# Both FFN openings of a two-layer kernel reordered, with products added at the second norm

### What does this kernel compute?

```python
# first layer (the middle of it left out)
x = x + gate1 * (merged @ w_out)
hffn = modulate(rmsnorm(x, g_norm2), shift2, scale2)
a, u = jnp.split(hffn @ w_ffn_in, 2, axis=-1)
x = x + gate2 * ((jax.nn.silu(a) * u) @ w_ffn_out)
x = rmsnorm(x, g_final)
# second layer (the middle of it left out)
x = x + mix @ w_out
h = rmsnorm_2(x, norm_ffn)
x = x + (jax.nn.silu(h @ w_ffn_gate) * (h @ w_ffn_up)) @ w_ffn_down
return rmsnorm_2(x, norm_final)
```

### Which lines change?

For the first FFN, the four differences are emitted in one block behind the second norm, low parts one difference later, in place of being spread over the side-by-side products; the high part of the fourth stands before the SiLU of one of the first products, the low part behind it. Six products that nobody reads are added at the second norm. For both FFNs the low parts of the first u rows are put off behind the second Strassen product, and weight quarters are prepared one item further ahead during the opening. For the second FFN, the low parts of the first two weight halves are taken out of the split and emitted between the evictions of the output projection, and the first difference is emitted at that projection's end.

```diff
         self.emit("split", n)
+        if not j.get("late"):
+            self.part_low(n)
+
+    def part_low(self, n):
+        j = self.jobs[n]
+        if j.get("late"):
+            self.emit("split_low", n)
         self.n_lo[j["lo"] + " w"] = self.n_lo.get(j["lo"] + " w", 0) + 1
...
     def combine_first(tag):
...
         for what, i in (("combo", 1), ("combo_high", 1), ("combo", 2), ("combo_high", 2), ("combo_low", 1),
                         ("combo", 3), ("combo_high", 3), ("combo_low", 2), ("combo_low", 3), ("combo", 4)):
-            combine_step(tag, what, i)
-
-    def combine_last(tag):
-        combine_step(tag, "combo_high", 4)
-        combine_step(tag, "combo_low", 4)
+            if (tag, what, i) != ("b", "combo", 1):
+                combine_step(tag, what, i)
 
     def norm2():
         p.flush()
+        emit("warm_n2", 6)
         factor("n2")
...
         if "a" in FAST:
-            p.fore.append(turns(setup2(), combine("a")))
-        else:
-            p.fore.append(setup2())
+            combine_first("a")
+        p.fore.append(setup2())
...
     def ffn(tag, x, wa, wu, u0, wd, lo):
-        held = []
+        held, open_rows = [], []
+
+        def close_rows():
+            for key, t in open_rows:
+                p.split_low(*key, "dve")
+                emit("ffn_u_low", tag, t)
+            open_rows.clear()
...
                     which_, t_, key_, n_ = held.pop(0)
+                    if which_ == "a" and t_ == int(tag == "a"):
+                        combine_step(tag, "combo_high", 4)
                     if which_ == "u":
-                        p.split(*key_, "dve")
+                        p.split_high(*key_)
+                        open_rows.append((key_, t_))
                     p.of["ffn_" + which_, tag, t_] = n_
                     emit("ffn_" + which_, tag, t_, n_)
                     give(("gemm", n_, 0))
-                    if (which_, *key_) == ("a", ("fb", 0), 1):
-                        combine_last(tag)
+                    if which_ == "a" and t_ == int(tag == "a"):
+                        combine_step(tag, "combo_low", 4)
...
-                        if state["next"] > i + (3 if m in (1, 2, 4, 5) else 2) or not p.done(len(p.units) - 6):
+                        if state["next"] > i + (4 if i < len(lead) and not lot else 3 if m in (1, 2, 4, 5) else 2) or not p.done(len(p.units) - 6):
...
                         product(i, *item)
+                        if item == (groups[0], 2):
+                            close_rows()
...
-                        p.job(b, half, au_job(which, f0 + t, (("f" + tag, lot), t), trio), x=x, lo=lo)
+                        p.job(b, half, au_job(which, f0 + t, (("f" + tag, lot), t), trio), x=x, lo=lo, late=tag == "b" and trio is not None)
                 if tag in FAST and lot == 0 and f2 == 0:
-                    stage(3 if tag == "a" else 1)
+                    stage(1.5 if tag == "a" else 1)
...
                         emit("out2_low", g)
+                    if f in (4, 6):
+                        p.part_low(n + 2)
+                    if f == KT - 1:
+                        combine_step("b", "combo", 1)
...
+            def warm_n2(n):
+                zb = free(pe, ("gemm", of["ffn_a", "a", 0], 0))
+                for _ in range(n):
+                    T.matmul(zb[:, :], MEAN[D], SQ[:, :], start=True, stop=True)
...
+            def split_low(n):
+                j = jobs[n]
+                src, hi, lo = weights(j)
+                ve.wait_ge("w_hi", j["hi"])
+                V.tensor_tensor(lo, src, hi, ALU.subtract).then_inc(s["w_lo_dve"], 1)
...
                 V.tensor_tensor(tt[:, :], gb[:, :], tt[:, :], ALU.mult).then_inc(empty(("gemm", n, 0)), 1)
-                emptied(ve, ("gemm", n, 0))
-                low(*fkey(tag, t), tt[:, :])
+
+            def ffn_u_low(tag, t):
+                emptied(ve, of_job("ffn_u", tag, t))
+                low(*fkey(tag, t), TMP[t % 4][:, :])
```

More of the change, by code:

```diff
@@ L657, in setup2 @@
             emit("bias_copy", hh)
[L659 to L680, removed]
     def combine_step(tag, what, i):
@@ L2059, in av @@
                 t.then_inc(s["av"], 1)
-            mine = {"cb": cb, "warm": warm, "n1_sum": n1_sum, "first": first, "k": job_k, "mult": mult, "sbvt": sbvt, "sbz": sbz, "sbt": sbt,
+            mine = {"cb": cb, "warm": warm, "warm_n2": warm_n2, "n1_sum": n1_sum, "first": first, "k": job_k, "mult": mult, "sbvt": sbvt, "sbz": sbz, "sbt": sbt,
                     "sbo": sbo, "rvt": rvt, "rs": rs, "rvv": rvv, "rsum": rsum, "gsum": gsum, "rt3": rt3_,
@@ L2112, in split @@
                 j = jobs[n]
[L2113 to L2116, removed]
+                if j["lo"] == "dve" and not j.get("late"):
+                    split_low(n)
+            def split_low(n):
[3 more added lines that the diff above has]
+                V.tensor_tensor(lo, src, hi, ALU.subtract).then_inc(s["w_lo_dve"], 1)
             def ada(n, half):
@@ L2586, in y @@
                     t.then_inc(s["v_y"] if f < KT - 1 else empty("n5"), 1)
-            mine = {"setup": setup, "setup_late": setup_late, "x_square": x_square, "split": split, "ada": ada, "mod1": mod1, "xr": xr,
+            mine = {"setup": setup, "setup_late": setup_late, "x_square": x_square, "split": split, "split_low": split_low, "ada": ada, "mod1": mod1, "xr": xr,
                     "sbz": sbz, "sbr": sbr, "sbvt": sbvt, "sbw": sbw, "proj_sb": proj_sb, "rot": rot, "rs": rs,
@@ L2591, in vector @@
                     "n2_low": n2_low, "combo": combo, "combo_low": combo_low, "sum": sum_, "quad_low": quad_low, "sums_end": sums_end,
-                    "part": part, "row_mult": row_mult, "row_low": row_low, "ffn_a": ffn_a, "ffn_u": ffn_u, "down": down, "m1": m1, "square": square, "x3": x3, "bias": bias, "fm": fm,
+                    "part": part, "row_mult": row_mult, "row_low": row_low, "ffn_a": ffn_a, "ffn_u": ffn_u, "ffn_u_low": ffn_u_low, "down": down, "m1": m1, "square": square, "x3": x3, "bias": bias, "fm": fm,
                     "gate": gate, "wit": wit, "score": score, "limit": limit, "best": best, "chosen": chosen, "gc": gc, "gd": gd,
```

### What did one profiled run look like?

The page is one execution under the profiler, slowest core; times in us unless marked ns, Lnnn a source line. Parts: engine busy times, 40 slices in busy tenths (PEclk is TensorE's granted clock), DMA queues, the critical chain, the costliest instruction groups (busy, mean ns, idle before and its releaser), DMA issues.

```text
span 1813.0 us, 25371 instructions
## 1 busy us (share of the span) xinstructions
PE 1776.7 (98%) x9948; PEld 1471.1 (81%) x9948; DVE 962.0 (53%) x1600; ACT 804.5 (44%) x1355; POOL 794.8 (44%) x607
## 2 busy tenths in 40 slices
PE   9999999999999999999999999999999999999997
PEld 7777778878788777877998899777776789889986
DVE  6567641443251303437664565648777676635754
ACT  6555541223232323435552354535456555424542
POOL 6434345555364534432540353144556237505740
PEclk9999999999999999998999999999999999999999
DMA  9321224544443222333333233423221213342332
GB/s 362 110 71 48 70 70 136 179 140 162 140 140 116 70 74 98 126 100 74 125 100 111 84 103 97 122 91 105 71 93 59 69 49 99 97 131 70 112 94 76
DMA packets 158872, 192.12 MB, mean 106 GB/s; under 512 B 10345, under 2 KB 141689, under 8 KB 158370
## 3 DMA queue, kind: packets, MB, share of 16 engines
q1 hardware_dynamic: 156898, 181.77, 31.0%
q0 software_dynamic: 1104, 5.24, 1.1%
q10 hardware_dynamic: 752, 3.49, 0.5%
HBM read 188.37 MB, written 4.72 MB: 107 GB/s over the span
## 4 chain that ended last, share of the span: by engine, by line
PE 89%; DVE 6%; ACT 3%; issue 2%; POOL 0%; DVEq 0%; ACTq 0%
PE bank L1799 18%; PE bank L1804 18%; PE bank L1801 18%; PE bank L1831 7%; PE bank L1833 6%; PE bank L1829 6%; PE bank L1908 2%; DVE wl L2322 1%; PE bank L1842 1%; PE bank_pair L1801 1%; PE bank_pair L1804 1%; PE bank_pair L1799 1%; PE bank_pair L1858 1%; DVE left L2159 1%; PE bank L1878 1%
## 5 line engine op out<-in xcount | busy, mean ns | idle before, releaser
L1799 PE MATMUL bank<-hH,wh 128*128 128x512 f32 x1040 | 426.8, 410 | 7.5 <-ACT tmps L2868 4.5
L3023 POOL TENSOR_TENSOR wl<-stg,wh 128x512 fp32r<-128x512 f32 x150 | 202.6, 1351 | 474.6 <-ACT wh L2632 474.5
L1804 PE MATMUL bank<-hL,wh 128*128 128x512 f32 x1040 | 408.1, 392 | 0.0
L1801 PE MATMUL bank<-hH,wl 128*128 128x512 f32 x1040 | 407.8, 392 | 0.0
L2632 ACT ACTIVATE wh<-stg 128x1024 fp32r<-128x1024 f32 (+2 forms) x222 | 216.6, 978 | 215.5 <-PE bank L1804 166.2
L3079 POOL TENSOR_TENSOR wl<-stg,wh 128x512 fp32r<-128x512 f32 x120 | 166.1, 1392 | 198.8 <-ACT wh L2821 198.7
L1799 PEld LDWEIGHTS bank<-hH,wh 128*128 128x128 f32 x1040 | 196.6, 189 | 65.4 <-issue 23.3
L1804 PEld LDWEIGHTS bank<-hL,wh 128*128 128x128 f32 x1040 | 196.4, 189 | 42.8 <-DVE hL L2275 0.3
L1801 PEld LDWEIGHTS bank<-hH,wl 128*128 128x128 f32 x1040 | 196.9, 189 | 39.2 <-issue 2.6
L3024 POOL TENSOR_TENSOR wl<-stg,wh 128x512 fp32r<-128x512 f32 x150 | 204.9, 1366 | 0.0
L2116 DVE TENSOR_TENSOR wl<-stg,wh 128x768 fp32r<-128x768 f32 (+2 forms) x72 | 75.9, 1059 | 66.2 <-ACT wh L2632 65.8
(11 more groups left out here) (393 smaller groups left out, 4057.8 us busy)
## 6 DMA issues: line engine op xcount, KB each, us to landing
stg<-in_w_in SPq DMA_DIRECT2D x54, 1024.0 KB, 5.2
stg<-in_w_ada_t SPq DMA_DIRECT2D x48, 512.0 KB, 4.7
stg<-in_w_ffn_in SPq DMA_DIRECT2D x22, 1024.0 KB, 5.1
stg<-in_w_ffn_gate SPq DMA_DIRECT2D x11, 1024.0 KB, 5.3
stg<-in_w_ffn_up SPq DMA_DIRECT2D x11, 1024.0 KB, 5.3
stg<-in_w_proj_ret SPq DMA_DIRECT2D x8, 1024.0 KB, 5.1
stg<-in_w_out SPq DMA_DIRECT2D x8, 1024.0 KB, 5.2
stg<-in_w_ffn_out SPq DMA_DIRECT2D x8, 768.0 KB, 4.7
```

The source lines that it names most:

```text
L1799: T.matmul(ps, wh, xh, start=j["first"] and k == 0, stop=False)
L1801: T.matmul(ps, wl, xh, start=False, stop=False)
L1804: t = T.matmul(ps, wh, xl, start=False, stop=j["stop"] and last)
L3023: G.tensor_tensor(lo[:, 0:h, :], src[:, 0:h, :], hi[:, 0:h, :], ALU.subtract)
```

### What were the times without the change?

| | |
|---|---|
| median of 3 runs | 1815.92 us (1814.25 to 1818.2) |
| the profiled execution, its own time | 1814.77 us |
| its span in the profile | 1813.0 us |
| TensorE matmul busy | 1776.7 us (98%) |
| VectorE, ScalarE, GpSimd busy | 962.0, 804.5, 794.8 us |
| chain that ended last | PE 89%, DVE 6%, ACT 3%, issue 2% |
| granted TensorE clock, mean | 0.994 |

### What did the forecast say?

TensorE, busy 98% of the span, was taken as the bound, with only its idle time and low clock at two openings to win. Gains of 6.5 and 4 us summed to 10.5 us: 1815.9 to about 1805.4 us, range 1801.5 to 1811.

### Did it help?

Run time went down by 0.9%.

| | before | whole change | ratio (95% interval) |
|---|---|---|---|
| first measurement, median | 1817.06 us | 1800.45 us (1800.28 to 1803.78) | 0.991 (0.9898 to 0.9922) |
| measured again, beside new runs of before | 1816.01 us | 1804.65 us (1802.39 to 1805.54) | 0.9935 (0.9917 to 0.9953) |
| profiled execution, time / span | 1814.77 / 1813.0 us | 1803.78 / 1802.0 us | |

The kernel is faster, by 16.6 us in the first measurement and by 11.4 us in the second. The start of the program, where no instruction is changed, differs from run to run: the first matmul of the first norm's sum began at 9.6 us in the profile of before, at 10.8 us in the first of after and at 13.5 to 13.8 us in others, and all that follows is shifted by it (the second norm's sum begins 799.2 to 799.5 us behind it in every trace).

What follows compares the result with a forecast made beforehand.

Steps and rivals of the forecast that it cites:

- the sum: Both FFN openings: 6.5 us counted at the first and 4 us at the second, 10.5 us in all.
- prices that the rows give: Profile rows at both openings: TensorE waits of 4.5, 3.0, 1.2 and 2.5 us; low-clock losses of 3.0, 2.3 and 1.5 us.
- TensorE's idle time in the two openings, and the low clock behind it, is all there is to win: Both FFN openings: TensorE is busy 98% of the span and no product is removed, so only these can be given back.
- The 4.5 us wait for the SiLU goes: First FFN opening: TensorE's 4.5 us wait for the bank that ScalarE's SiLU frees was to disappear.
- If the added products hold the clock, the three products end near 832 us and TensorE waits 2.5 us for the next weight's low part: First FFN opening: low part due about 835 us; the 2.5 us wait costs back most of the clock's 3.0 us.
- The first opening gives 6.5 us of 9.8 us: First FFN opening: 6.5 us counted of 9.8 us, allowing for a new 2.5 us wait for the next weight's low part.
- The second opening gives 4 us: Second FFN opening: 2.5 us of waiting and 1.5 us of low clock, counted as 4 us with the evictions' 1.2 us.
- The rows' low parts are put off, so the first quarter sum is ready in time: Second FFN opening: with the fourth difference rounded before the SiLU too, this was to give back 2.5 and 1.5 us.
- Everything behind keeps the shift: After the openings: all later work is bound by TensorE and keeps the gain, 10.5 us in sum.
- The range from 1801.5 us: Whole kernel: 1805.4 us predicted, range 1801.5 to 1811 us; chance of faster 0.88, within 0.2% 0.08, slower 0.04.

### Why was the prediction right in direction, and too small in its sum?

The main cause of the gain: with the four differences and the SiLU ahead of the work that waits, and the first rows' low parts behind it, TensorE no longer stands still between its plain products and its first Strassen products. From the second norm to the first Strassen product of the first FFN it takes 31.2 us instead of 38.9 us, and from the second FFN's first product to its first down product 143.5 us instead of 150.1 us; this is 14.2 us, and the whole from the second norm to the end is 12.4 to 14.7 us shorter in two traces. The first opening changed alone took 7.1 us off the median, the second alone 4.2 us, together 11.3 us, beside 11.4 us for the whole change measured again.

The step that failed is the sum, 6.5 us for the first opening and 4 us for the second. The traces have 7.7 and 6.3 to 6.5 us. It took off 3.3 and 1.2 us from prices that the rows give. Of the 3.3 us only 2.1 us were paid, and not as the wait that was forecast; the 1.2 us were not paid at all, and about 1 us came on top behind the second opening. It also added up prices that are not independent. Which of the edits at an opening gave how much was tried for the added products and the late rows alone.

- *TensorE's idle time in the two openings, and the low clock behind it, is all there is to win: right.* No product was taken out, and the change at the first opening alone (1809.64 against 1816.73 us) and at the second alone (1812.53 us) each gave a part.
- *The 4.5 us wait for the SiLU goes: right.* It was no price by itself, though. With the second opening alone changed, TensorE's clock was higher behind the norm and this wait was 5.6 us instead; the fourth product began 31.1 us behind the norm's sum either way. VectorE and ScalarE set that time, and the low clock behind the norm was hidden in it. In the changed kernel that product begins 25.5 us behind the sum.
- *If the added products hold the clock, the three products end near 832 us and TensorE waits 2.5 us for the next weight's low part: wrong in place, nearly right in what it comes to.* The low part ended at 835.95 us, about as said. But the added products are twelve matmuls and ran for 4.75 us, past the norm's 3.0 us of idle time; the real products began 7.4 us behind the norm's sum instead of 5.8 us, and ended when the low part came: the time of the wait was spent at the norm. Without the added products the three products began 1.5 us sooner, took 1.4 us longer and ended at the same low part, 25.7 us behind the norm's sum in both kernels. The stretch is 31.2 us too, and the time 1804.76 us, against 1804.65 us with them in the second measurement (1800.45 us in the first; the stretches decide here). The Trainium skill ("TensorE: Matmul & The Clock Gate", What's actually happening) has two levels, 1.2 and 2.4 GHz, with activity releasing the throttle. The traces agree on the two levels: matmuls of 512 columns start 0.43 us apart after the norm's wait in the kernel before and 0.23 us apart behind the added products.
- *The first opening gives 6.5 us of 9.8 us: it gave 7.7 us.* The 9.8 us were the SiLU's wait (4.5 us) and the work lost to the low clock behind the norm (3.0 us) and behind that wait (2.3 us). Read from the fourth product, the gain is 5.6 us by its earlier start and 2.3 us of clock behind it, less 0.2 us. Of the 3.3 us taken off, the 2.5 us for the wait came as 2.1 us for the added products, which ran past the gap; 0.8 us stood on no row.
- *The second opening gives 4 us: mis-sized the most.* It gave 6.5 us: 1.5 us up to the first Strassen product, 3.9 us in it (2.5 us of waiting, 1.4 us of clock), and about 1 us in small steps behind it, whose cause was not traced. The rows summed to 5.2 us, and the 1.2 us that I took off stood on no row.
- *The rows' low parts are put off, so the first quarter sum is ready in time: the wrong product.* Making them at once in the changed kernel cost 6.7 us (1811.34 against 1804.65 us), since the third product's low part then stands behind a row that waits 1.18 us for ScalarE; TensorE's idle 1.7 to 1.8 us there, in two waits, was followed by the low clock in both openings. Putting them off in the kernel before, without the earlier differences, gave nothing (ratio 0.9995, 0.9986 to 1.0005).
- *Everything behind keeps the shift: nearly.* Of four traces with the whole new order at the first opening, or all of it but the added products, two had a weight block late near 865 us, which took back 2 us; in the other two TensorE did not wait for it.
- *The range from 1801.5 us:* the first median, 1800.45 us, lies 1.05 us below it, the second, 1804.65 us, inside. The sum of 10.5 us was 2 to 4 us too small, and I had no term for the start of the program, which moved by 4 us between traces although no instruction there differs: the first norm's sum began at 9.6 to 13.8 us, behind products that ran at two paces. That the second median lies so near 1805.4 us is in part luck: its trace has the late start (13.8 us) and behind the second norm 14.7 us less.

### What carries over to other kernels?

Where engines work through fixed lists, look in each list for the item that waits for another engine and stands before one that TensorE wants next; move either of the two, and then look at the next product too, for the wait may only move on. A filler that keeps the clock up gains nothing where the next thing to be waited for is on another engine that is no faster for it, and a filler longer than the gap costs time of its own (here 4.75 us in a gap of 3.0 us). A wait and a low clock ahead of it are one price and not two, if another engine sets when the wait ends. With a change of half a per cent, compare stretches that begin at the change: the start of a run may differ by as much as the change.

### What did the runs show of the hardware that was not expected?

TensorE's clock did not follow the longest wait alone. After single waits of 0.2 and 1.05 us at the second opening, with the rows put off alone, the granted clock stayed at 1.00; so it did after the 1.2 us wait at the second opening of the kernel before, and after the 1.42 us wait for a late weight block in the changed kernel. But two waits close together, 0.4 or 0.5 us and then 1.3 us, in the kernel with the rows at once, were followed by the lower level: windows of 4 us had 0.73 and 0.81, and the next ones 0.84 and 0.76.

Nor did the length of the low stretch. Behind the same 3.0 us wait at the second norm, with the same instructions, the kernel before had windows of 4 us at 0.73, 0.50 and 0.91, about 6.9 us at 1.2 GHz, and the kernel with the second opening alone changed had 0.90 and 0.68, about 3.4 us; without the added products it was 0.90 and 0.67. The Trainium skill ("TensorE: Matmul & The Clock Gate", What's actually happening) calls the number of products at the low level variable from run to run of one kernel, at its start. The traces show the same behind a wait in the middle of it.
